# Memory read with its features as rows: the head and the first projection of a two-model decoder kernel

## The chip, the cores and the metric

The kernel runs on one core of a Trainium2 chip. The metric is the device time of one execution in microseconds (us), lower is better. The engines are TensorE (PE in the profile; PEld is its loading of stationary operands), VectorE (DVE), ScalarE (ACT), GpSimd (POOL) and SyncE (SP), each with its own instruction list, worked off in order, and joined by semaphores. Transfers (DMA) are asked for by SP, POOL or ACT and run on 16 shared transfer engines.

## What is computed

A decoder of two layers with cross-attention to a memory, followed by a second model of two layers. Sequence and memory have 256 rows of 2048 features, in float32. What the change touches is the beginning: the normed memory, its first key and value projection, and the first mixer.

```python
def first_block(x, mem, positions, norm_mix, norm_xattn, norm_ffn, norm_memory, ...):
    cos_a, sin_a = rope_tables(positions, HEAD_DIM)
    cos_i, sin_i = rope_tables(positions, IDX_DIM)
    memn = rms_norm(mem, norm_memory)            # x * rsqrt(mean(x*x) + 1e-6) * gain
    for i in range(DEPTH):
        h = rms_norm(x, norm_mix[i])
        if i % 2 == 0:
            x = x + pool_mixer(h, pool_w[ia], pool_scale[ia])     # differences to window means, then 4 group matmuls
        else:
            x = x + dsa_attention(h, attn_w_in[ib], attn_w_out[ib], cos_a, sin_a, cos_i, sin_i)
        x = x + memory_cross_attention(rms_norm(x, norm_xattn[i]), memn, xattn_w_q[i], xattn_w_kv[i], xattn_w_o[i])
        x = x + swiglu(rms_norm(x, norm_ffn[i]), ffn_w_in[i], ffn_w_out[i])
    return rms_norm(x, norm_final)
...
def memory_cross_attention(h, memn, w_q, w_kv, w_o):
    kv = (memn @ w_kv).reshape(B, M, 2, X_HEADS, X_HEAD_DIM)
    ...
```

## The kernel before

Every projection runs in units. A unit is 2 k-tiles (2 x 128 rows of a weight) by 512 columns, 512 KB. SP loads it into one of four slots of `w_raw` (`load_linear`, L368; the transfer itself is L389). ScalarE rounds it to the high part `w_hi` (`act_split`, L403), VectorE makes the rest `w_lo` (`dve_split`, L410). TensorE multiplies it with the activations, which lie turned (features as partitions) and are split in the same way as `actT_hi` and `actT_lo`: eight matmuls of 512 columns with `w_hi` (L494), four with `w_lo` (L502), for two tiles of rows. SP asks for unit v when the low part of unit v - 4 is made (L386); ScalarE splits unit v when TensorE is through with unit v - 4.

The first projection, `kv0`, has 16 units: two column blocks (b = 0, keys; b = 1, values) with 8 units each over the 16 k-tiles. Its order is `units_of` (L336): all of block 0 and then all of block 1. Both blocks accumulate in PSUM, block 0 in banks 0 and 1, block 1 in banks 2 and 3.

Memory comes with its 256 rows as partitions (`mem_s`) and is turned on TensorE by `pe_turn` (L741), in 8 chunks of 2 k-tiles (4 transposes each, L769). ScalarE scales a chunk by the gain and rounds it (`act_turn`, L786), VectorE makes the low part (`dve_turn`, L802). Chunks 0 and 1 are turned ahead of unit 0, the others two at a time behind units 0, 1 and 3 (the list `owed`, paid by `pay`). A unit j of block 0 waits for chunk j (`ready_of`).

ScalarE and VectorE have more to do beside the units of kv0; step t of their lists follows the split of unit t + 4. `act_norm_steps` (L629) and `dve_norm_steps` make the row norms: two squares with sums on ScalarE (L645), the variance on VectorE (L674), the root on ScalarE (L649), the reciprocal root on VectorE (L658 to L662). For memory they stand at steps 5, 6 and 7, for x (`mix0`) at 9, 10 and 12. `dve_angles` (L1867 to L1876) and `act_angles` (L1880) make the rotation tables, at step 7. For x the last step also scales `band` (L687), the matrix of the pool mixer. When kv0 is through, TensorE multiplies x by that band (L758 to L762), chunk by chunk, and the projection `pool` follows, with its weights by units again.

POOL asks for x in four blocks of 512 KB (L2191), each behind a unit of kv0 (units 0, 2, 4 and 6), then for band and pscale (1 MB each).

TensorE begins with two warm matmuls on zeros (L2243) and has a third between chunks 0 and 1 (L2246).

## Time and profile before

| | |
|---|---|
| median of three runs | 2965.68 us (2965.3 to 2966.76) |
| span of the profiled execution | 2964.8 us |
| TensorE busy | 2946.0 us, 99% of the span |
| VectorE, ScalarE busy | 68%, 49% |
| transferred | 549 MB, 185 GB/s in the mean |
| first matmul of unit 0 of kv0 | at 10.07 us |
| first band matmul behind kv0 | at 57.65 us |

The profile is one execution, taken on the chip. Its page gives the busy time of each engine and the chain of work that ended last; the trace behind it gives every instruction with its start, its length and, in brackets, the idle time ahead of it with what ended it. Times are in us from the span's start. TensorE's matmuls are pipelined: a matmul of 512 columns shows 0.39 us, while one follows the other after 0.227. Both executions and span are compared by differences: the span leaves 0.9 us of the median outside.

### The profile page before, as it was taken

Reading aid. Unit: us, or ns where it says so; the run is one execution under the profiler, and the core shown is the slowest. Engines: PE = TensorE matmul, PEld = TensorE weight load, DVE = VectorE, ACT = ScalarE, POOL = GpSimd, SP = SyncE. Lnnn points to the kernel's source line nnn. Section 1 sums busy time; section 2 is a strip of 40 time slices with the busy share of each in tenths; the row PEclk is TensorE's granted clock in tenths of the full one; section 3 lists DMA queues with packets and bytes.
Section 4 is the critical chain, followed back from the end, with each engine's and each line's share of the span. In section 5 each row is a group of like instructions: output and inputs, shape, how many; then the busy total and the mean of one; then the engine's idle time right before and its main releaser. Section 6 shows DMA issues by size and latency. Waiting matters only on the chain.

```text
span 2964.8 us, 38105 instructions
## 1 busy us (share of the span) xinstructions
PE 2946.0 (99%) x13686; PEld 2422.5 (82%) x13686; DVE 2020.7 (68%) x2680; ACT 1461.3 (49%) x1824; POOL 290.0 (10%) x265
## 2 busy tenths in 40 slices
PE   9999999999999999999999999999999999999999
PEld 7888888888888778888888888888788788878877
DVE  6756766766557868657667656667786687777764
ACT  6554444444445554554444444455555545455553
POOL 0110000000005431100000000003300000520000
PEclk9999999999999999999999999999999999999999
DMA  7666666666666546666666666666555555655455
GB/s 265 226 183 193 190 197 192 192 192 197 192 193 192 157 135 202 196 190 192 191 194 194 188 197 192 189 199 194 163 157 163 156 184 182 187 150 165 147 170 171
DMA packets 281234, 549.44 MB, mean 185 GB/s; under 512 B 16928, under 2 KB 19760, under 8 KB 280720
## 3 DMA queue, kind: packets, MB, share of 16 engines
q1 hardware_dynamic: 276928, 531.45, 59.0%
q0 software_dynamic: 4176, 16.26, 1.6%
q8 instruction: 82, 1.34, 0.2%
q14 instruction: 48, 0.39, 0.0%
HBM read 540.82 MB, written 6.82 MB: 185 GB/s over the span
## 4 chain that ended last, share of the span: by engine, by line
PE 96%; ACT 1%; DVE 1%; issue 1%; DMA 0%; SPq 0%; ACTq 0%
PE ps L494 24%; PE ps L1018 22%; PE ps L550 14%; PE ps L502 12%; PE ps L1025 11%; PE ps L521 7%; PE ps L1171 1%; PE ps L1238 1%; PE ps L1271 1%; ACT w_hi L403 0%; PE ps L1146 0%; DVE w_lo L410 0%; PE ps L828 0%; PE ps L769 0%; PE ps L1299 0%
## 5 line engine op out<-in xcount | busy, mean ns | idle before, releaser
L410 DVE TENSOR_TENSOR w_lo<-w_raw,w_hi 128x1024 fp32r<-128x1024 f32 x1008 | 1252.9, 1246 | 860.4 <-ACT w_hi L403 851.2
L403 ACT ACTIVATE w_hi<-w_raw 128x1024 fp32r<-128x1024 f32 x1008 | 1066.3, 1059 | 1371.3 <-PE ps L502 552.3
L1018 PE MATMUL ps<-w_hi,actT_hi 128*128 128x512 f32 x1408 | 548.1, 389 | 0.0
L1018 PE MATMUL ps<-w_hi,actT_lo 128*128 128x512 f32 x1408 | 547.8, 389 | 0.0
L550 PE MATMUL ps<-w_hi,actT_hi 128*128 128x512 f32 x960 | 387.0, 403 | 5.0 <-ACT pall L574 5.0
L1025 PE MATMUL ps<-w_lo,actT_hi 128*128 128x512 f32 x1408 | 376.3, 389 | 0.0
L550 PE MATMUL ps<-w_hi,actT_lo 128*128 128x512 f32 x960 | 374.8, 390 | 0.0
L494 PE MATMUL ps<-w_hi,hidT_hi 128*128 128x512 f32 x864 | 318.9, 390 | 0.8 <-DVE hidT_hi L1327 0.8
L1018 PEld LDWEIGHTS ps<-w_hi,actT_hi 128*128 128x128 f32 x1408 | 264.4, 188 | 54.9
L1025 PEld LDWEIGHTS ps<-w_lo,actT_hi 128*128 128x128 f32 x1408 | 264.3, 188 | 54.9
L1018 PEld LDWEIGHTS ps<-w_hi,actT_lo 128*128 128x128 f32 x1408 | 264.2, 188 | 54.7
L494 PE MATMUL ps<-w_hi,hidT_lo 128*128 128x512 f32 x736 | 286.3, 389 | 0.0
L521 PE MATMUL ps<-w_lo,actT_hi 128*128 128x512 f32 x960 | 261.9, 389 | 0.0
L550 PEld LDWEIGHTS ps<-w_hi,actT_hi 128*128 128x128 f32 x960 | 180.3, 188 | 52.1 <-issue 11.9
L502 PE MATMUL ps<-w_lo,hidT_hi 128*128 128x512 f32 x800 | 213.9, 389 | 0.0
L521 PEld LDWEIGHTS ps<-w_lo,actT_hi 128*128 128x128 f32 x960 | 180.2, 188 | 38.2
L550 PEld LDWEIGHTS ps<-w_hi,actT_lo 128*128 128x128 f32 x960 | 180.5, 188 | 35.0 <-issue 0.7
L494 PEld LDWEIGHTS ps<-w_hi,hidT_hi 128*128 128x128 f32 x864 | 161.9, 188 | 34.3 <-issue 1.1
L502 PEld LDWEIGHTS ps<-w_lo,hidT_hi 128*128 128x128 f32 x800 | 150.2, 188 | 31.3
L1076 DVE STREAM_TRANSPOSE ps<-hid 32x256 f32<-32x256 f32 x352 | 160.4, 456 | 6.3
L962 POOL COPY x<-sg 128x1024 f32 (+1 forms) x14 | 27.2, 1945 | 1402.4 <-DVE sg L942 1367.3
L494 PEld LDWEIGHTS ps<-w_hi,hidT_lo 128*128 128x128 f32 x736 | 138.1, 188 | 28.5
(311 smaller groups left out, 3169.3 us busy)
## 6 DMA issues: line engine op xcount, KB each, us to landing
w_raw<-ffn_w_in SPq DMA_DIRECT2D x352, 512.0 KB, 4.4
w_raw<-w_in SPq DMA_DIRECT2D x256, 512.0 KB, 3.7
w_raw<-ffn_w_out SPq DMA_DIRECT2D x176, 512.0 KB, 4.7
w_raw<-w_out SPq DMA_DIRECT2D x64, 512.0 KB, 4.4
w_raw<-attn_w_in SPq DMA_DIRECT2D x48, 512.0 KB, 3.8
w_raw<-xattn_w_kv SPq DMA_DIRECT2D x32, 512.0 KB, 6.5
w_raw<-attn_w_out SPq DMA_DIRECT2D x32, 512.0 KB, 3.7
w_raw<-xattn_w_q SPq DMA_DIRECT2D x16, 512.0 KB, 3.8
```

What stands on the lines that cost most here:

```text
L403: nc.scalar.activation(w_hi[:, v % NS], w_raw[:, v % NS], ACT.Copy).then_inc(w_hi_done, 1)
L410: nc.vector.tensor_tensor(w_lo[:, v % NS], w_raw[:, v % NS], w_hi[:, v % NS].bitcast(F32), ALU.subtract).then_inc(w_lo_done, 1)
L494: nc.tensor.matmul(ps[:, 2 * half + tb, 0:li.width], lhs(ks[kk], tb), w_hi[:, s, c:c + li.width], start=(j == 0 and kk == 0 and part == 0) ...
L502: mm = nc.tensor.matmul(ps[:, 2 * half + tb, 0:li.width], hi(ks[kk], tb), w_lo[:, s, c:c + li.width], start=False, stop=(j == li.units - 1 ...
L521: mm = nc.tensor.matmul(ps[:, 2 * half + tb], hi(k, tb), w_lo[:, s, kk * CB:(kk + 1) * CB], start=False, stop=(k == KT - 1))
L550: nc.tensor.matmul(ps[:, 2 * half + tb], lhs(k, tb), w_hi[:, s, kk * CB:(kk + 1) * CB], start=(k == 0 and part == 0), stop=False)
L1018: nc.tensor.matmul(ps[:, 2 * b + tb], lhs[:, k, tb * P:(tb + 1) * P], w_hi[:, s, kk * CB:(kk + 1) * CB], start=(k == 0 and part == 0), sto ...
L1025: mm = nc.tensor.matmul(ps[:, 2 * b + tb], actT_hi[:, k, tb * P:(tb + 1) * P], w_lo[:, s, kk * CB:(kk + 1) * CB], start=False, stop=(k == ...
L1076: ins = nc.vector.transpose(ps[32 * f:32 * f + 32, 4:6].rearrange("p b (k h t) -> p h (b k) t", k=2, h=TB) [:, :, :, 32 * a:32 * a + 32], ...
L1171: mm = nc.tensor.matmul(o, un["q"][h], un["k"][h], start=un["row"] is None, stop=un["row"] is None or h >= 2)
L1238: mm = nc.tensor.transpose(ps[:, psum + t // 4, (t % 4) * P:(t % 4 + 1) * P], S(n)[:, SLOT[h], kb * P:(kb + 1) * P], ident[:])
L1271: mm = nc.tensor.matmul(out, un["v"](h, kb), pt[:, kb:2, kb * 4 + h, :], start=(kb == 0), stop=(kb == 1))
```

## The change

Memory is given twice: with its rows as before (for the squares) and, as a new input `c_memT`, with its features as rows. The turned copy is loaded in 8 chunks into `memT_raw`; `act_mem` and `dve_mem` take the place of `act_turn` and `dve_turn` and read from SBUF. TensorE turns none of it, and the count of turned chunks in the waits of all later turns is lowered by 8 (`UNTURNED`). kv0 takes its units by turns, block 0 and block 1 for each pair of k-tiles. The first unit's 512 KB are two transfers with a semaphore each, and are split in two halves. The rows of memory come later, behind units 5, 7, 9 and 10, the identity behind unit 12. The gains and chunk 0 are asked for on ScalarE's queue. The norms' steps, the memory's chunks and the angles stand at other steps; three warm matmuls stand together at the beginning.

```diff
         def units_of(name, i):
+            if name == "kv0":
+                return [(b, j) for j in range(li.units) for b in range(2)]
...
-                    if v == 0:
-                        sp.dma_start(ident[:], a["c_ident"]).then_inc(ident_in, 16)
-                        sp.dma_start(mem_s[:, :, 0:SEQ], mem_rows[:, :, 0:SEQ]).then_inc(mem_first, 16)
-                        sp.dma_start(gcols[:], a["c_gcols"]).then_inc(gcols_in, 16)
-                    if v in (2, 4, 6):
-                        m = v // 2
-                        sp.dma_start(mem_s[:, :, m * CB:(m + 1) * CB], mem_rows[:, :, m * CB:(m + 1) * CB])\
-                            .then_inc(mem_in[m], 16)
+                    if 2 <= v <= 14 and v % 2 == 0:
+                        c = v // 2
+                        sp.dma_start(memT_raw[:, 2 * c:2 * c + 2], memT_cols[:, 2 * c:2 * c + 2]).then_inc(memT_in[c], 16)
                     if v >= NS:
                         sp.wait_ge(w_lo_done, v - NS + 1 + i * li.body)
...
+                    if v == 0:
+                        for kk, landed in enumerate((w_first, w_loaded[0])):
+                            sp.dma_start(dst[:, kk:kk + 1], li.w[:, k0 + kk:k0 + kk + 1, bass.ds(c0, li.width)])\
+                                .then_inc(landed, 16)
+                        continue
                     sp.dma_start(dst, li.w[:, k0:k0 + UK, bass.ds(c0, li.width)])\
                         .then_inc(w_loaded[v % NS], 16)
-                    if v == 0:
-                        sp.dma_start(mem_s[:, :, SEQ:CB], mem_rows[:, :, SEQ:CB]).then_inc(mem_in[0], 16)
+                    if v in (5, 7, 9, 10):
+                        m = (5, 7, 9, 10).index(v)
+                        sp.dma_start(mem_s[:, :, m * CB:(m + 1) * CB], mem_rows[:, :, m * CB:(m + 1) * CB])\
+                            .then_inc(mem_in, 16)
+                    if v == 12:
+                        sp.dma_start(ident[:], a["c_ident"]).then_inc(ident_in, 16)
...
             def squares(h):
                 if h == 0 and name == "mem":
-                    act.wait_ge(mem_first, 16)
-                    for b in range(4):
-                        act.wait_ge(mem_in[b], 16)
+                    act.wait_ge(mem_in, 64)
...
+        def act_mem(act, c):
+            act.wait_ge(memT_in[c], 16)
+            g = GAINS.index("mem")
+            for k in (2 * c, 2 * c + 1):
+                ins = nc.scalar.activation(actT_hi[:, k], memT_raw[:, k], ACT.Copy, scale=gcols[:, g, k:k + 1])
+            ins.then_inc(t_hi_done, 1)
+
+        def dve_mem(dve, c):
+            dve.wait_ge(t_hi_done, c + 1)
+            g = GAINS.index("mem")
+            for k in (2 * c, 2 * c + 1):
+                ins = nc.vector.scalar_tensor_tensor(out=actT_lo[:, k], in0=memT_raw[:, k], scalar=gcols[:, g, k:k + 1],
+                                                     in1=actT_hi[:, k].bitcast(F32), op0=ALU.mult, op1=ALU.subtract)
+            ins.then_inc(t_lo_done, 1)
...
             for b in range(4):
-                pool.wait_ge(w_used, 2 * b + 1)
+                pool.wait_ge(w_used, 2 * b + 2)
                 pool.dma_start(x[:, :, b * CB:(b + 1) * CB], x_rows[:, :, b * CB:(b + 1) * CB]).then_inc(x_in, 16)
...
-            for _ in range(2):
+            for _ in range(3):
                 nc.tensor.matmul(ps[:, 7], warm[:, 0:P], warm[:], start=True, stop=True)
-            pe.wait_ge(ident_in, 16)
-            pe_turn(pe, "mem", mem_s, mem_first, 16, part=(0, 1))
-            nc.tensor.matmul(ps[:, 7], warm[:, 0:P], warm[:], start=True, stop=True)
-            pe_turn(pe, "mem", mem_s, mem_in[0], 16, part=(1, 2))
-            for m in range(1, 4):
-                owed["pe"].append(((0, 1, 3)[m - 1], lambda m=m: pe_turn(pe, "mem", mem_s, mem_in[m], 16,
-                                                                         part=(2 * m, 2 * m + 2))))
             pe_linear(pe, "kv0", *xT, t_lo_done, ready_of("mem"))
...
         def _(act):
+            act.dma_start(gcols[:], a["c_gcols"]).then_inc(gcols_in, 16)
+            for c in range(1):
+                act.dma_start(memT_raw[:, 2 * c:2 * c + 2], memT_cols[:, 2 * c:2 * c + 2]).then_inc(memT_in[c], 16)
...
+            act_mem(act, 0)
+            act.wait_ge(w_first, 16)
+            nc.scalar.activation(w_hi[:, 0, 0:CB], w_raw[:, 0, 0:CB], ACT.Copy).then_inc(w_first_hi, 1)
+            act.wait_ge(w_loaded[0], 16)
+            nc.scalar.activation(w_hi[:, 0, CB:2 * CB], w_raw[:, 0, CB:2 * CB], ACT.Copy).then_inc(w_hi_done, 1)
             act_split(act, 1, first=True)
+            act_mem(act, 1)
             act_split(act, 2, first=True)
             act_split(act, 3, first=True)
...
+            norms = {t: step for name, src, at_ in (("mem", mem_s, (6, 8, 9)), ("mix0", x, (10, 11, 12)))
+                     for t, (_, step) in zip(at_, act_norm_steps(act, name, src))}
             def in_kv0(i, b, j):
+                t = 8 * b + j
+                if t % 2 == 0 and t <= 10:
+                    act_mem(act, t // 2 + 2)
+                if t in norms:
+                    norms[t]()
+                if t == 7:
+                    act_angles(act)
...
         def _(dve):
+            norms = {t: step for name, at_ in (("mem", (9, 10)), ("mix0", (12, 13)))
+                     for t, (_, step) in zip(at_, dve_norm_steps(dve, name))}
             def in_kv0(i, b, j):
+                t = 8 * b + j
+                if t == 14:
+                    dve.wait_ge(ident_in, 16)
+                    vlink(nc.vector.tensor_copy(sel[0:104], ident[0:104, 104:112]))
...
+                if t % 2 == 0 and t <= 10:
+                    dve_mem(dve, t // 2 + 2)
+                if t in norms:
+                    norms[t]()
+                if t == 7:
+                    dve_angles(dve)
+                if t == 8:
                     dve_cosines(dve)
...
+    arrays["c_memT"] = np.ascontiguousarray(g["mem"][0].T.reshape(KT, P, SEQ).transpose(1, 0, 2).reshape(P, KT * SEQ))
```

## Rows read from the trace of the kernel before

**Rows 1.** The page: busy time, share of the span and instructions of each engine.

```profile
PE 2946.0 (99%) x13686; PEld 2422.5 (82%) x13686; DVE 2020.7 (68%) x2680; ACT 1461.3 (49%) x1824; POOL 290.0 (10%) x265
```

**Rows 2.** TensorE in time: start, length, line, operands, count [idle before, releaser].

```profile
5.11 0.98 PE L769 MATMUL ps<-ident,mem_s 128*128 128x128 f32 x4
...
9.30 1.12 PE L769 MATMUL ps<-ident,mem_s 128*128 128x128 f32 x4 [2.35 <-DMA mem_s<-mem]
10.07 0.78 PE L494 MATMUL ps<-w_hi,actT_hi 128*128 128x512 f32 x1
...
17.76 1.03 PE L769 MATMUL ps<-ident,mem_s 128*128 128x128 f32 x8
18.55 0.48 PE L494 MATMUL ps<-w_hi,actT_hi 128*128 128x512 f32 x1
...
30.45 0.39 PE L494 MATMUL ps<-w_hi,actT_hi 128*128 128x512 f32 x1
...
33.17 0.39 PE L494 MATMUL ps<-w_hi,actT_hi 128*128 128x512 f32 x1
...
57.65 0.38 PE L758 MATMUL ps<-band,x 128*128 128x128 f32 x2
```

**Rows 3.** Stretches: length, busy per engine, then granted clock, DMA share, GB/s.

```profile
7.00:9.30 2.30, 0.00 (x0) 0.00 (x1) 0.88 (x2) 0.76 (x2) 0.00 (x0) 0.99 1.01 369
9.30:12.70 3.40, 3.40 (x10) 2.90 (x11) 2.47 (x4) 2.12 (x4) 0.00 (x0) 0.50 1.05 398
...
79.50:80.90 1.40, 0.03 (x1) 0.07 (x2) 1.40 (x5) 1.06 (x1) 0.00 (x0) 1.00 0.24 45
80.90:84.00 3.10, 3.10 (x18) 2.72 (x19) 2.92 (x3) 1.57 (x4) 0.83 (x1) 1.00 0.39 149
```

**Rows 4.** The same view, for the transfers of the first 24 us.

```profile
0.00:7.00 7.00, 5.49 (x10) 2.22 (x10) 0.48 (x1) 2.29 (x4) 1.46 (x6) 1.00 0.52 143
7.00:15.00 8.00, 5.70 (x25) 4.87 (x26) 4.75 (x7) 4.13 (x7) 0.43 (x1) 0.79 1.04 386
7.00:24.00 17.00, 14.70 (x68) 12.40 (x69) 13.27 (x25) 11.09 (x18) 1.44 (x2) 0.90 1.03 374
16.00:19.00 3.00, 3.00 (x19) 2.57 (x18) 2.92 (x9) 2.73 (x5) 0.00 (x0) 1.00 0.99 346
```

**Rows 5.** The page's transfers: 256 later units, KB each, median us to landing.

```profile
w_raw<-w_in SPq DMA_DIRECT2D x256, 512.0 KB, 3.7
```

**Rows 6.** ScalarE in time, columns as in rows 2.

```profile
6.20 0.84 ACT L786 ACTIVATE actT_hi<-ps,gcols 128x256 fp32r<-128x256 f32 x2 [3.96 <-PE ps L769]
8.58 1.06 ACT L403 ACTIVATE w_hi<-w_raw 128x1024 fp32r<-128x1024 f32 x1 [1.54 <-DMA w_raw<-xattn_w_kv]
...
31.68 1.90 ACT L645 ACTIVATE xn<-mem_s 128x2048 f32<-128x2048 f32 x1
...
42.98 0.37 ACT L1880 ACTIVATE sinT<-ang 128x192 f32<-128x192 f32 x1 [2.71 <-DVE ang L1876]
...
46.54 1.91 ACT L645 ACTIVATE xn<-x 128x2048 f32<-128x2048 f32 x1
...
53.30 1.28 ACT L649 ACT_TABLE_LOAD   x1
```

**Rows 7.** VectorE in time, columns as in rows 2.

```profile
7.16 0.88 DVE L802 SCALAR_TENSOR_TENSOR actT_lo<-ps,gcols,actT_hi 128x256 fp32r<-128x256 f32 x2 [5.75 <-ACT actT_hi L786]
...
40.10 0.17 DVE L1867 CAST posf<-pos 128x2 f32<-128x2 int32 x1
...
42.69 0.26 DVE L1876 TENSOR_SCALAR ang<-ang 128x192 f32<-128x192 f32 x1
...
49.52 1.23 DVE L410 TENSOR_TENSOR w_lo<-w_raw,w_hi 128x1024 fp32r<-128x1024 f32 x1 [0.74 <-ACT w_hi L403]
...
54.83 0.17 DVE L658 RECIPROCAL rr<-rt 128x2 f32<-128x2 f32 x1
...
55.83 0.91 DVE L687 TENSOR_SCALAR band<-band,rr 128x576 f32<-128x576 f32 x2
```

More of the change, by code:

```diff
@@ L196, in program @@
         x_in = sem("x_in")
-        mem_first = sem("mem_first")
+        w_first = sem("w_first")
         warm_set = sem("warm_set")
@@ L200, in program @@
         last_in = [sem("last_in0"), sem("last_in1")]
-        mem_in = [sem(f"mem_in{b}") for b in range(4)]
+        mem_in = sem("mem_in")
+        memT_in = [sem(f"memT_in{c}") for c in range(8)]
         row_in = sem("row_in")
@@ L489, in body @@
                             c = kk * li.width
+                            if us == 0 and kk == 1:
+                                pe.wait_ge(w_hi_done, 1)
                             for tb in range(TB):
@@ L2325, in _ @@
         def _(act):
+            act.dma_start(gcols[:], a["c_gcols"]).then_inc(gcols_in, 16)
+            for c in range(1):
+                act.dma_start(memT_raw[:, 2 * c:2 * c + 2], memT_cols[:, 2 * c:2 * c + 2]).then_inc(memT_in[c], 16)
             act.wait_ge(warm_set, 1)
             nc.scalar.activation(table[:], warm[:, 0:1], ACT.Copy)
[L2329 to L2331 removed]
+            act.wait_ge(gcols_in, 16)
+            act_mem(act, 0)
[3 more added lines that the diff above has]
+            nc.scalar.activation(w_hi[:, 0, CB:2 * CB], w_raw[:, 0, CB:2 * CB], ACT.Copy).then_inc(w_hi_done, 1)
             act_split(act, 1, first=True)
+            act_mem(act, 1)
             act_split(act, 2, first=True)
[L2334 removed]
             act_split(act, 3, first=True)
[L2336 to L2339 removed]
+            norms = {t: step for name, src, at_ in (("mem", mem_s, (6, 8, 9)), ("mix0", x, (10, 11, 12)))
+                     for t, (_, step) in zip(at_, act_norm_steps(act, name, src))}
             def in_kv0(i, b, j):
[L2342 to L2344 removed]
+                t = 8 * b + j
[5 more added lines that the diff above has]
+                    act_angles(act)
             copy_values = act_copy_out(act, "kv0", lambda i, b: xkv[:, :, b * CB:(b + 1) * CB], rmem, RSTD["mem"],
@@ L2419, in _ @@
             dve.wait_ge(gcols_in, 16)
-            dve_turn(dve, "mem", "mem", part=(0, 1))
+            dve_mem(dve, 0)
             dve_split(dve, 0, first=True)
-            dve_turn(dve, "mem", "mem", part=(1, 2))
             dve_split(dve, 1, first=True)
+            dve_mem(dve, 1)
             dve_split(dve, 2, first=True)
-            dve_turn(dve, "mem", "mem", part=(2, 4))
             dve_split(dve, 3, first=True)
@@ L2428, in _ @@
                 .then_inc(fing_done, 1)
-            dve.wait_ge(ident_in, 16)
-            vlink(nc.vector.tensor_copy(sel[0:104], ident[0:104, 104:112]))
-            for r in range(0, 104, 32):
-                vmark(nc.vector.tensor_copy(sel[r:r + 8], ident[r:r + 8, r:r + 8]))
-            owed["dve"] += [(1, lambda: dve_turn(dve, "mem", "mem", part=(4, 6))),
-                            (3, lambda: dve_turn(dve, "mem", "mem", part=(6, 8)))]
-            owed["dve"] += dve_norm_steps(dve, "mem") + [(7, lambda: dve_angles(dve))]
-            norm = dve_norm_steps(dve, "mix0")
-            def in_kv0(i, b, j):
-                if b == 1 and j == 0:
+            norms = {t: step for name, at_ in (("mem", (9, 10)), ("mix0", (12, 13)))
+                     for t, (_, step) in zip(at_, dve_norm_steps(dve, name))}
+            def in_kv0(i, b, j):
+                t = 8 * b + j
+                if t == 14:
+                    dve.wait_ge(ident_in, 16)
+                    vlink(nc.vector.tensor_copy(sel[0:104], ident[0:104, 104:112]))
+                    for r in range(0, 104, 32):
+                        vmark(nc.vector.tensor_copy(sel[r:r + 8], ident[r:r + 8, r:r + 8]))
+                if t % 2 == 0 and t <= 10:
[5 more added lines that the diff above has]
+                if t == 8:
                     dve_cosines(dve)
-                for at_, step in norm:
-                    if b == 1 and at_ == j:
-                        step()
             split_turns(dve, dve_split, "kv0", mid=in_kv0)
```

30 lines of the change are left out of this document (13 added, 17 removed).

## Prediction

> **What bounds the kernel now.** I read the page first. TensorE is busy 99% of the span [rows 1]: a change is worth only what it takes off TensorE's list or out of its waits. All edits lie in the head and the first projection (kv0), so next comes TensorE in order of time [rows 2]. After three warm matmuls it waits 2.35 us for memory, and the first real matmul starts at 10.07. In the steady part one unit follows the other after 2.72 us (30.45 to 33.17), all matmul. The 8 transposes at 17.76 hold the next unit back to 18.55, 0.8 us. kv0 ends, and the band matmuls of the pool mixer begin, at 57.65. Everything behind that instant is unchanged, so **the whole effect is how far the 57.65 moves**. The granted clock comes third [rows 3]: after the idle stretch from 7.0 to 9.3, 0.50 for 3.4 us, the lower of its two levels; after the idle stretch from 79.5 to 80.9 it stayed at 1.00. 3.4 us at half the clock do the work of 1.7: 1.7 us lost. Last come the transfers [rows 4, 5] and the order of the work on ScalarE and VectorE [rows 6, 7], which set when kv0 may end.
>
> The 2965.68 us are a median of three runs; the profiled execution has a span of 2964.8, so 0.9 us lie around it. I count differences on the span and add them to the median.
>
> **The change on TensorE.** Removed: 24 transposes between units, three groups of 0.8, 2.4 us. The first eight lay in the head. Start of unit 0: it needs chunk 0 of the turned memory scaled (ScalarE) and split (VectorE), and half a weight unit split. The 512 KB of first weights become two transfers, the first asked for at 0.75; chunk 0 (256 KB) is asked for on ScalarE's queue behind 80 KB of gains. The 256 KB of memory that before came second, 320 KB with the identity ahead, were in when their transposes began at 5.11 [rows 2]; the 512 KB of first weights, 912 KB with all ahead, when ScalarE's split began at 8.58 [rows 6]. Chunk 0 has 592 to 848 KB around it: in between 5.1 and 8.58, I take 6.2, nearer the first because its rows are 2 KB long and not 1 KB. Then 0.84 us on ScalarE, 0.88 on VectorE [rows 6, 7] (the SBUF source is taken as PSUM: a 128x1024 split from SBUF takes 1.06, a 128x2048 square 1.90, so 256 columns come to 0.42 each) and two hand-offs: unit 0 at 8.0, between 6.9 and 10.4. The half weights (some 0.64 by the same slope) are ready before the chunk is split, so dividing the first transfer buys little. The third warm matmul now follows the first two at once and is through before unit 0 can start. If TensorE never waited, kv0 would end at 8.0 + 16 x 2.72 = 51.5: 6.1 us earlier. That is the face value.
>
> **What now sets the end of kv0.** The band matmuls wait for the scaled band, which needs the row norms of x, and these stand at the end of a list on ScalarE and VectorE, both strictly in order. Before, the list was met just in time: squares of x at 46.54, band scaled at 56.74, TensorE there at 57.65 [rows 2, 6, 7], 0.9 us of slack. The change puts the squares of memory at steps 6 and 8, of x at 10 and 11, and six of the eight memory chunks (even steps 0 to 10) among them. From the start of the first memory square the sum, by rows 6 and 7, is: square 1.9, weight split 1.05, its low part on VectorE 1.23, angles 2.85 (40.10 to 42.95; ScalarE stands waiting for them at step 7, its table load beside), sines 0.5: **7.5**. Split 1.0, chunk 6 0.8, square 1.9, split 1.0: **4.7**. Root of memory's variance, behind VectorE's low part (1.23) and two small instructions (some 0.2 each), its table load (1.28) beside: **1.6**. Split, chunk 7, square of x, split, square of x, split: 1.0 + 0.8 + 1.9 + 1.0 + 1.9 + 1.0 = **7.6**. Low part, variance, root once more (no table load now, 1.28 saved): **1.6**. Split 1.0, low part 1.2, then reciprocal root and band scaling 1.9 (54.83 to 56.74): **4.1**. With 0.1 for hand-offs, together 27.2 us. The end of kv0 can thus not come before (first memory square) + 27.2, however fast TensorE is. Nothing here was on the path before by this much, because the squares of memory lay at 31.68 and 26 us were there to 57.65.
>
> When does the first memory square start? It stands behind unit 6 on TensorE, one split and chunk 5: 8.0 + 7 x 2.72 + 1.06 + 0.84 = 29.0, if the rows of memory are there. They come in four transfers behind the weights of units 5, 7, 9 and 10, all on SP's queue, and the square waits for all four. Ahead of the last one's end stand 11 weight units (5632 KB), 5 chunks (1280), the four (2048), ScalarE's 336 and three blocks of x from POOL's queue (1536; released after units 1, 3 and 5, so at 13 to 24 us): 10,832 KB, 11.1 million bytes. Before, 1.0 MB moved in the first 7 us (143 GB/s), then 386 GB/s to 15 us, and 374 over the whole of 7 to 24 us, with the transfer engines fully busy (shares 1.04 and 1.03) [rows 4]. With 374 to 386 the remaining 10.1 MB have moved at 34.0 to 33.1 us. Landing takes about 2 us more (512 KB of later weights take 3.7 us in the median [rows 5], of which 1.4 move them). The longer rows may save some of the slow beginning: all of it, 386 from 2 us on, would be 2.4 us; I take half, 1.2. That gives 34.8 to 33.9, and between the ends of 32.7 (no slow beginning) and 36.0 (the old one at 374) I take 34.0, **5.0 us after ScalarE gets there**. ScalarE then holds back splits and chunks 6 and 7: chunk 6 is split at 34.0 + 7.5 + 1.0 + 0.8 + 0.9 = 44.2, where TensorE wants it at 8.0 + 12 x 2.72 = 40.6, so TensorE also stops inside kv0, but the list's end comes later still: 34.0 + 27.2 = 61.2, +3.5 us against 57.65.
>
> **The clock at that point.** TensorE, through with kv0 at about 56, idles over 4 us before the band matmuls. The bounds are the idle 1.4 us that cost nothing and the idle 2.3 us that cost 1.7 [rows 3]; the stretch is longer than both, I take 1.7. The loss at the head is gone or moved, but lies ahead of the list and pays nothing.
>
> **Edits with one answer.** POOL's waits move by one unit (x asked for after units 1, 3, 5, 7): the last block is asked for at 30 and wanted by the list at 49. The identity and the small selection copies go behind the band on VectorE, where 2.5 us of split work hid the first pool chunk before; one further unit of pool time covers them. Later chunks' counters change names, not time. The first block's copy out moves from step 7 to 14, behind the last root, beside VectorE's band scaling.
>
> Sum: +3.5 + 1.7 = +5.2, 2965.7 + 5.2 = **2970.9 us**, 0.18% above, which is just inside the 0.2% (5.9 us) that a measurement of this kernel can tell from no change.
>
> The Trainium skill, DMA: Bandwidth & Descriptors, Specifications, gives one core about 358 GB/s of HBM. By it the last rows of memory would land at 7 + 10.1 MB / 358 GB/s + 2 = 37.2 us, and the sum would be an estimated +8.4. The trace speaks against it as a limit: 386 GB/s over 8 us and 398 over 3.4 us [rows 3, 4].
>
> **Rivals.**
> (a) Face value: the list fits, TensorE ends kv0 at 51.5: 2965.7 - 6.1 = 2959.6. For it: ScalarE idles several times before 31 us. Against it: 29.0 + 27.2 = 56.2 even with every transfer in time.
> (b) Transfers in time, list alone: band ready at 56.2, -1.4, and the clock's 1.7 gives it back: 2966.0; without the clock's loss and with unit 0 at 6.9, 2963.2. For it: the beginning may move its bytes far faster than before. It decides if the memory rows land before 29 us, which wants over 400 GB/s from 2 us on.
> (c) Slower: transfers share the engines worse. Where POOL's x ran beside SP's queue (16 to 19 us), the engines were 0.99 busy but moved 346 GB/s [rows 4]; now three such blocks lie inside the stretch. At 346 the rows land at 7 + 10.1 MB / 346 GB/s + 2 = 38.2, band at 65.4: +7.7 + 1.7 = +9.4, 2975.1. It decides by over 0.2% where they land after 34.6 us (34.6 + 27.2 - 57.65 + 1.7 = 5.9), which is near.
> (d) The change doesn't do what it says: chunk 0 lands last and unit 0 starts at 10 as before. Of itself nothing, since the list waits for the transfers: within 1 us of the forecast.
>
> **How the numbers follow.** Forecast with (d) (memory rows at 31 to 34.6 us): 0.43, between 2968.0 and 2971.6. Case (b): 0.13. Case (c), from its deciding point up: 0.36. Case (a): 0.08, which alone is faster by over 0.2%. So faster 0.08, same 0.56, slower 0.36. The range, 2963.0 to 2975.2, leaves out (a) and the far end of (c).
>
> **What would show it.** In the changed profile: no transposes of memory; unit 0 at about 8 us with the clock at 1.00; ScalarE idle some 5 us before the first square of memory, released by a transfer of memory rows; TensorE stopping at unit 12 for the low part of memory chunk 6, and again before the first band matmul, released by VectorE's band scaling at about 61 us; the clock at 0.50 behind it. I am wrong if that square starts at 29 (b), if the band is ready at 52 (a: then the angles or the roots overlap in a way that I added up in a row), or if the transfers run at 346 or 400 GB/s in the stretch from 7 to 33 us.

## The result

| | kernel before | changed kernel |
|---|---|---|
| median of five runs | 2965.68 us (2965.3 to 2966.89) | 2977.1 us (2975.28 to 2979.79) |
| profiled execution: span | 2964.8 us | 2973.7 us |
| first band matmul (end of kv0) | 57.65 us [rows 2] | 63.95 us |

The changed kernel is slower: ratio 1.0037, 95% interval 1.0026 to 1.0049, or 11.4 us. The forecast was 2970.9 us and "no change" (by its own measure of 0.2%) as the likeliest; both were wrong, and the time lies 1.9 us above the range.

TensorE is as full as in [rows 1]; the page's first row of the changed kernel (busy us, share of the span, instructions):

```profile
PE 2946.0 (99%) x13654; PEld 2420.2 (81%) x13654; DVE 2021.5 (68%) x2680; ACT 1460.8 (49%) x1824; POOL 289.1 (10%) x265
```

So only the order of events tells. TensorE in time; columns: start us, duration, engine, line, operation, tiles and shape, then the idle time before it and what ended it. These are all its waits of over 0.3 us between the warm matmuls and the pool.

```profile
7.87 0.47 PE L508 MATMUL ps<-w_hi,actT_hi 128*128 128x512 f32 x1 [1.78 <-DVE actT_lo L764]
25.30 0.47 PE L508 MATMUL ps<-w_hi,actT_hi 128*128 128x512 f32 x1 [0.84 <-DVE actT_lo L764]
31.39 0.47 PE L508 MATMUL ps<-w_hi,actT_hi 128*128 128x512 f32 x1 [0.41 <-DVE actT_lo L764]
37.49 0.47 PE L508 MATMUL ps<-w_hi,actT_hi 128*128 128x512 f32 x1 [0.38 <-DVE actT_lo L764]
47.77 0.77 PE L508 MATMUL ps<-w_hi,actT_hi 128*128 128x512 f32 x1 [4.55 <-DVE actT_lo L764]
63.95 0.49 PE L787 MATMUL ps<-band,x 128*128 128x128 f32 x2 [2.65 <-DVE band L699]
```

The head is as promised: unit 0 at 7.87, no transposes. The face value would be the end of kv0 at 51.4. Then TensorE waits for low parts of memory chunks, 4.55 us at unit 12, and 2.65 us for the scaled band. Against [rows 2] the 2.2 us won at unit 0, the clock's 1.7 there and the transposes' 2.4 have become a loss of 6.3.

ScalarE of the changed kernel, same columns, answers to [rows 6]:

```profile
22.04 1.06 ACT L412 ACTIVATE w_hi<-w_raw 128x1024 fp32r<-128x1024 f32 x1 [4.05 <-DMA w_raw<-xattn_w_kv]
...
28.14 1.06 ACT L412 ACTIVATE w_hi<-w_raw 128x1024 fp32r<-128x1024 f32 x1 [3.29 <-DMA w_raw<-xattn_w_kv]
...
34.24 1.06 ACT L412 ACTIVATE w_hi<-w_raw 128x1024 fp32r<-128x1024 f32 x1 [3.29 <-DMA w_raw<-xattn_w_kv]
...
36.00 1.90 ACT L657 ACTIVATE xn<-mem_s 128x2048 f32<-128x2048 f32 x1
...
44.01 0.36 ACT L1909 ACTIVATE sinT<-ang 128x192 f32<-128x192 f32 x1 [2.81 <-DVE ang L1905]
...
59.66 0.20 ACT L661 ACTIVATE rt<-nv 128x2 f32<-128x2 f32 x1 [1.37 <-DVE nv L686]
```

Three times ScalarE stands 3 to 4 us for weights; in between comes a round of two weight units, a chunk, a block of memory's rows and a block of x, every 6.1 us. The first memory square starts at 36.00, 4.3 us later than in [rows 6]. VectorE's band scaling, the last link, is at 62.97 against 55.83 in [rows 7].

SyncE asks for the weights of unit 10 and, right behind them, for the last block of memory's rows:

```profile
24.39 0.37 SPq L394 DMA_DIRECT2D w_raw<-xattn_w_kv  x1
24.80 0.47 SPq L398 DMA_DIRECT2D mem_s<-mem  x1
```

The trace has the weights landed 9.8 us after their request, at 34.2, and the rows 10.8 us after theirs, at 35.6. So rows and ScalarE are ready for the first square within 0.4 us of each other.

Stretches of the changed kernel (length, busy time per engine, granted clock, DMA share, GB/s), answering to [rows 3] and [rows 4]:

```profile
0.00:7.00 7.00, 4.63 (x6) 1.74 (x6) 0.64 (x2) 2.66 (x5) 1.46 (x6) 1.00 0.65 203
7.00:15.00 8.00, 7.13 (x31) 5.93 (x32) 6.51 (x9) 5.54 (x8) 0.71 (x1) 1.00 0.92 322
15.00:24.00 9.00, 9.00 (x41) 7.47 (x40) 4.11 (x5) 4.09 (x8) 0.72 (x1) 1.00 1.02 375
24.00:32.00 8.00, 6.75 (x30) 5.01 (x29) 5.06 (x8) 3.66 (x5) 1.42 (x3) 1.00 1.05 387
32.00:40.00 8.00, 7.62 (x34) 5.98 (x33) 2.46 (x5) 4.89 (x7) 0.54 (x1) 1.00 1.05 399
40.00:48.00 8.00, 3.45 (x16) 2.59 (x15) 6.06 (x15) 5.19 (x7) 0.54 (x1) 0.88 1.03 390
...
46.10:52.90 6.80, 5.13 (x12) 4.10 (x13) 4.42 (x8) 6.64 (x10) 0.00 (x0) 0.50 0.75 231
63.95:70.00 6.05, 6.05 (x51) 5.97 (x52) 4.91 (x12) 3.91 (x10) 0.00 (x0) 1.00 0.79 230
...
2827.90:2831.30 3.40, 3.40 (x12) 2.25 (x12) 1.23 (x1) 1.28 (x3) 0.00 (x0) 0.50 0.74 205
```

The transfer engines are full from 15 to 48 us, and not quite (0.92) from 7 to 15. The clock fell to 0.50 in the wait at unit 12, which cost nothing in this execution, since TensorE waited again before the band; there it stayed at 1.00. It fell once more at 2827.9, after TensorE had stood 1.80 us. The kernel before has the same stop, ended at 2819.22 (1.78 us), and kept its clock.

**Where the 11.4 us are.** Spans differ by 8.9: 6.3 at the first band matmul, 0.8 at one stop at 1205 us, 1.6 at 2828, the rest too small to place. The other 2.5 are a matter of which execution was profiled: later runs show 1.8 to 1.9 us outside the span (here 2975.51 - 2973.7), so the profiled execution of before, with 2964.8, took about 2966.7, near the top of these five runs and not the median, and that of the changed kernel is 1.6 below its median.

### The profile page after: what moved, and what is told of

It reads as the page before. It is cut to its first block, busy times and chain, and to the rows that moved or that the text cites. A ratio compares the mean times of both kernels' runs of the same rounds, so it can differ in the third digit from the quotient of the medians.

```text
span 2973.7 us, 38040 instructions
## 1 busy us (share of the span) xinstructions
PE 2946.0 (99%) x13654; PEld 2420.2 (81%) x13654; DVE 2021.5 (68%) x2680; ACT 1460.8 (49%) x1824; POOL 289.1 (10%) x265
## 4 chain that ended last, share of the span: by engine, by line
PE 94%; DVE 2%; ACT 2%; DMA 1%; issue 1%; SPq 0%; ACTq 0%; DVEq 0%
PE ps L508 23%; PE ps L1047 21%; PE ps L564 14%; PE ps L516 12%; PE ps L1054 11%; PE ps L535 7%; DMA w_raw<-xattn_w_kv 1%; PE ps L1200 1%; DVE w_lo L419 1%; ACT w_hi L412 1%; PE ps L1267 1%; PE ps L1300 1%; PE ps L857 0%; PE ps L1175 0%; PE ps L1328 0%
## 5 line engine op out<-in xcount | busy, mean ns | idle before, releaser
L508 PE MATMUL ps<-w_hi,actT_hi 128*128 128x512 f32 (+1 forms) x416 | 161.2, 388 | 8.0 <-DVE actT_lo L764 8.0
```

What stands on the lines that cost most here:

```text
L508: nc.tensor.matmul(ps[:, 2 * half + tb, 0:li.width], lhs(ks[kk], tb), w_hi[:, s, c:c + li.width], start=(j == 0 and kk == 0 and part == 0) ...
```

## The experiments

Two theories. **List**: the band comes late because of the order of ScalarE's and VectorE's work between the first memory square and the band. **Transfers**: it comes late because 2 MB more are fetched through full transfer engines. Edits are to the changed kernel unless said otherwise. The kernel before was run along each time, with medians of 2965.26 to 2966.68; ratios are to it, and since the batches ran on different chips, the ratios compare runs of different batches best. Rows come from one execution of each kernel, whose time can lie some us from the median.

**Angles at step 2.**

```
-                if t == 7:
+                if t == 2:
                     act_angles(act)     # dve_angles likewise; dve_cosines 8 -> 3
```

> The angles and sines move from step 7 to step 2, where VectorE and ScalarE stand idle in the changed kernel; no byte is moved. Theory List (the list of ScalarE and VectorE from the first square of memory to the scaled band sets the end of kv0): the stretch from the split at 38.85 us to the split at 44.53 us shrinks by 4.6 us (the wait of 2.81, the sines 0.5, the table load 1.28 that is beside the wait), the wait of 4.55 us at unit 12 goes below 1, the first band matmul comes at 59.3 us instead of 63.95, and the time is 4 to 5 us below the changed kernel's: 2972.5. Rival Transfers (the weights' and chunks' landings alone set it, the list follows them): the first square stays at 36.0 and the first band matmul moves by less than 1.5 us: 2976.

Measured: 2978.02 us, ratio 1.0038 (1.0025 to 1.0051). ScalarE, then TensorE, then a stretch:

```profile
28.28 0.36 ACT L1909 ACTIVATE sinT<-ang 128x192 f32<-128x192 f32 x1 [2.84 <-DVE ang L1905]
35.65 1.06 ACT L412 ACTIVATE w_hi<-w_raw 128x1024 fp32r<-128x1024 f32 x1 [3.10 <-DMA w_raw<-xattn_w_kv]
```

```profile
63.62 0.79 PE L787 MATMUL ps<-band,x 128*128 128x128 f32 x2 [4.20 <-DVE band L699]
```

```profile
63.40:77.10 13.70, 13.48 (x56) 12.81 (x57) 6.75 (x16) 4.64 (x11) 0.00 (x0) 0.50 0.33 110
```

The list lost its 2.8 us at step 7 and the band came 0.3 earlier. The stop merely moved to step 2; low parts came late there, so SyncE (SP) asked late for the next weights, and the list's start went to 37.4. Then the clock stayed at 0.50 for 13.7 us behind the band: against the kernel before, the shift of equal matmuls grew from 6.0 to 12.5 us. This speaks against List alone, but the edit itself moved the start of the list; the run with the angles apart, below, is nearly free of that (36.43).

**Memory's rows not loaded.**

```
-                    if v in (5, 7, 9, 10):
...
+                if name == "mem":
+                    nc.scalar.activation(out[:, h].rearrange("p (k t) -> p k t", k=8), memT_raw[:, 0:8], ACT.Square,
+                                         accum_out=ss[:, h:h + 1]).then_inc(sq_done, 1)
+                    return
```

> The rows of memory are not loaded at all (2 MB less); the two squares of memory are taken over half of the turned copy instead, with the same 2048 columns each, so the list keeps its length. Left out with it: the right norm of memory. Theory Transfers-start-the-list: three of the four blocks of rows lie ahead of unit 10's weights, 1.57 MB at 386 GB/s are 4.1 us, so the first square starts at 31.9 instead of 36.0, the first band matmul at 59.9, the time is 4 us below the changed kernel's: 2973. Rival (the list starts when TensorE is through with unit 6, whatever the bytes): first square within 1 us of 36.0, time 2976 to 2977.

**Both edits.**

> The angles at step 2 and no rows of memory loaded (the squares taken over the turned copy; the right norm of memory is left out). Theory List plus Transfers: both gains add, first square at 31.9, first band matmul at 55.2, time 8 to 9 us below the changed kernel's: 2968.5. Rival (only one of the two is binding): no better than the better of the two runs before by more than 1 us. If TensorE's own work were the bound, the first band matmul would come at 7.9 + 43.5 = 51.4.

Measured: 2973.78 us, ratio 1.0023 (1.0014 to 1.0033), and 2971.87 us, 1.0017 (1.0008 to 1.0027). ScalarE's first square and TensorE of the first, then TensorE of the second with the stretch behind it:

```profile
31.37 1.90 ACT L654 ACTIVATE xn<-memT_raw 128x2048 f32<-128x2048 f32 x1
```

```profile
58.30 0.79 PE L787 MATMUL ps<-band,x 128*128 128x128 f32 x2 [4.25 <-DVE band L699]
```

```profile
57.47 0.79 PE L787 MATMUL ps<-band,x 128*128 128x128 f32 x2 [3.92 <-DVE band L699]
```

```profile
56.20:69.90 13.70, 12.43 (x53) 12.04 (x54) 7.75 (x19) 5.69 (x12) 0.00 (x0) 0.50 0.42 116
```

Without the rows the band is 5.6 us earlier and kv0 almost without waits (one of 0.42, then none). But the band is still ready only where the kernel before has it, and TensorE stands some 4 us for it. In the first kernel the list decides: from the square at 31.37 to the band it takes 26.9 us, with no wait for weights in it. (Its profiled execution took 2969.75 us, 4.0 below the median of this kernel.) In the second the list is shorter by the angles, but the band gains only 0.8 us, because ScalarE stands 2.09 and 1.80 us for weights again. The second kernel's matmuls are 0.18 us ahead of the kernel before at the first band matmul and 5.8 behind it after the stretch at 0.50. Each theory explains a part.

**The norm of x first.** Angles at step 2; x asked for after units 0, 1, 3, 4, squares at steps 7 and 8; memory's rows behind the weights of units 10 to 13, squares at 11 and 12.

> Everything is computed. The angles at step 2; x asked for after units 0, 1, 3 and 4, its squares at steps 7 and 8 and its root at 9, its band scaled at 10; the rows of memory behind units 10 to 13 and their squares at 11 and 12, the root at 13. Theory List: the band is scaled by about 40 us, nothing of the list stands between TensorE and the band, weights and chunks land in time because only x competes early (2.1 MB in place of 4.2): kv0 ends at 51.4 to 53 us and the time is 2960 to 2962, 4 to 6 us below the kernel before. Rival (the bytes of the turned copy are too many even so): units 6 to 10 wait for weights as in the changed kernel and the first band matmul comes after 56 us, time above 2964.

Measured: 2969.93 us, ratio 1.0010 (1.0001 to 1.0019). TensorE:

```profile
8.26 0.77 PE L508 MATMUL ps<-w_hi,actT_hi 128*128 128x512 f32 x1 [2.57 <-DVE actT_lo L764]
...
52.80 0.76 PE L508 MATMUL ps<-w_hi,actT_hi 128*128 128x512 f32 x1 [3.11 <-DVE actT_lo L764]
```

No wait for the band is left. The loss has moved into kv0: chunk 7, 3.11 us, since weights came late again. The clock was at 0.50 behind both of these stops. The time is 7.2 us below the changed kernel's and not below that of the kernel before.

**Angles ahead of everything**, alone and with x first:

```
             nc.vector.memset(warm[:], 0.0).then_inc(warm_set, 1)
+            dve_angles(dve)             # sines at step 1, cosines at step 2
             dve.wait_ge(gcols_in, 16)
```

> The changed kernel, but VectorE makes the angles before everything else, while it waits for the gains (about 4.5 to 7.4 us), and ScalarE takes the sines at step 1. Unlike an edit that puts them at step 2, no low part of the weights stands behind them, so no later weights are asked for late. List: the first memory square stays at 36.0 (rows of memory land there), the list behind it is shorter by the 2.8 us that ScalarE stood for the angles and the 0.5 of the sines, so the first band matmul goes from 63.95 to about 60.5, and the time to about 2973.6. Transfers: what the list gives up is taken by waits for weights behind 36 us; band at 63 or later, 2976 or more. Unit 0 starts up to 0.9 us later than 7.87 (angles in front of the first low part), which pays nothing because TensorE waits later anyway. If the wait ahead of the band stays near 4 us with the granted clock falling behind it, 2 to 6 us come on top.

> As the run with the angles ahead, and the norm of x comes before that of memory: x is asked for after units 0, 2, 4, 6, its squares stand at steps 8 and 9, its root at 10, the band at 11; the rows of memory go behind the weights of units 12 to 15, their squares at steps 11 and 12, root at 13. Everything is computed. Order: the end of the transfers and the list no longer stand before the band; nothing but single waits under 1 us in kv0, first band matmul at 52 to 54, the face value of the change: 2960 to 2962. Transfers: the 2 MB of the turned copy are too many for kv0 in any order; waits of TensorE in kv0 of 3 us or more together, first band matmul at 56 or later, 2964 or more.

Measured: 2980.69 us, 1.0050 (1.0037 to 1.0064), and 2978.42 us, 1.0042 (1.0029 to 1.0056). VectorE of the second, and its TensorE:

```profile
8.70 0.17 DVE L1896 CAST posf<-pos 128x2 f32<-128x2 int32 x1 [7.29 <-DMA pos<-c_pos]
```

```profile
12.48 0.76 PE L508 MATMUL ps<-w_hi,actT_hi 128*128 128x512 f32 x1 [6.00 <-DVE actT_lo L764]
70.85 0.77 PE L508 MATMUL ps<-w_hi,hidT_hi 128*128 128x512 f32 x1 [7.49 <-DVE hidT_lo L831]
```

A mistake of mine that teaches something: the 1 KB of positions, asked for at 1.97, was there only at 8.7, beside the big first transfers, and unit 0 started 4.6 and 4.7 us late. The second kernel's other rows are still of use. From 12.48 TensorE runs without a stop to the first band matmul at 57.84, so x first does take the band off the list. But memory's norm is now late: ScalarE's copy out of the first block waits for it and stands ahead of the pool's first turned chunk, 7.49 us.

**TensorE held busy** with four warm matmuls before unit 12 and two before the band.

> The changed kernel with six more of the matmuls that warm TensorE at the start, into a PSUM bank that is free: four in the 4.55 us wait before unit 12, two in the 2.65 us wait before the band. They add nothing to the result. Clock: the executions of the changed kernel lie between 2975.3 and 2979.8 because the granted clock falls at the band in some of them; with TensorE held busy the clock stays at 1.00 there, the times lie within 2 us of each other and at or below 2975.5. Waits alone: the clock has no part in it, the time stays at 2977 with the same spread, or above by what the six matmuls overrun their waits. The first band matmul at 63.9 either way, since the list sets it.

Measured: 2976.89 us (2973.64 to 2979.32), ratio 1.0037 (1.0024 to 1.0051). TensorE and a stretch:

```profile
62.02 0.49 PE L790 MATMUL ps<-band,x 128*128 128x128 f32 x2 [1.97 <-DVE band L702]
```

```profile
62.90:69.70 6.80, 6.80 (x35) 6.80 (x33) 3.86 (x11) 3.11 (x7) 0.00 (x0) 0.50 0.59 180
```

Inconclusive: the spread is as wide as before, and the clock fell here after 1.97 us of idle, where the changed kernel kept it after 2.65. The first memory square started at 35.09 here, released by the rows of memory after 0.51 us: which of the two comes last, ScalarE or the rows, changes from kernel to kernel.

**First weights in one transfer again**, one part of the change undone.

> The changed kernel with its first weights in one transfer of 512 KB again (one of the three parts of the change undone; the two halves are still split one by one). Unit 0 starts at 7.9 to 8.6 instead of 7.87, since it then waits for the whole unit and not for half. List and transfers: nothing behind it moves, first band matmul at 63.9, 2977 within 1.5 us.

Measured: 2978.59 us, ratio 1.0045 (1.0029 to 1.0060). Unit 0 at 9.33 after 2.56 us of idle, band at 64.99. Halving the first transfer buys 1.5 us at unit 0, more than the 0.7 expected, and nothing at the end that these runs can tell (the intervals overlap).

**Angles apart**: VectorE at step 2, sines at step 4, cosines at step 5.

> The changed kernel; VectorE makes the angles at step 2, ScalarE takes the sines only at step 4 and VectorE the cosines at step 5, so that neither engine stands for the other and unit 0 keeps its place (in the run with the angles ahead of everything, the positions landed at 8.7 us and unit 0 went to 12.5; in the run with both at step 2, ScalarE stood 2.84 us). List: the first memory square stays near 36.0 and the list behind it loses 3.3 us, band at 60.6, 2973.7 (as the bands in the runs differ by what the clock does, 2972 to 2976). Transfers: VectorE's 2.85 us at step 2 still delay low parts and so SP's next requests; memory rows land later by as much as the list is shorter, band at 63 or later, 2976 or more.

Measured: 2978.36 us, ratio 1.0031 (1.0020 to 1.0042). TensorE and ScalarE:

```profile
63.10 0.80 PE L787 MATMUL ps<-band,x 128*128 128x128 f32 x2 [3.36 <-DVE band L699]
```

```profile
43.73 1.06 ACT L412 ACTIVATE w_hi<-w_raw 128x1024 fp32r<-128x1024 f32 x1 [3.39 <-DMA w_raw<-xattn_w_kv]
```

Neither engine stands for the other now, and unit 0 is in its place. Yet the band is only 0.9 us earlier: where ScalarE stood for the angles, it now stands for weights. This is the cleanest answer to the list alone. It is given by the place of the band and not by the time: in this execution (2979.39 us) another 2.9 us are lost behind the band and 4.4 at a stop at 1209 us, at both places with the granted clock at 0.50.

**Angles apart, x first, a fourth warm matmul.**

> As the run with the angles apart, and: the norm of x ahead of that of memory (x asked for after units 0, 1, 3, 4, squares at steps 8 and 9, root at 10; memory's rows behind the weights of units 12 to 15, squares at 11 and 12, root at 13), and a fourth warm matmul, so that TensorE is idle under 1.2 us before unit 0. Everything is computed. Order: unit 0 at 8.0 with the clock at 1.00, waits in kv0 under 1.5 us together, first band matmul at 52 to 54, no wait over 3 us for the first turned chunk of the pool; 2960 to 2963. Transfers: too many bytes before the band in any order; waits in kv0 of 3 us or more, band at 56 or later or the pool's first unit late by as much, 2964 or more.

Measured: 2974.95 us, ratio 1.0025 (1.0016 to 1.0034). Transfers won: chunk 7 late by 4.52 us at unit 14, and 4.30 at the pool's first unit for the same reason as above.

**The kernel before with 2 MB more.** Eight transfers of 256 KB as the changed kernel makes them, into SBUF that nobody reads.

```
+                    if 2 <= v <= 16 and v % 2 == 0:
+                        sp.dma_start(again[...], mem_rows[...]).then_inc(again_in, 16)
```

> The kernel before, untouched but for 2 MB more on SP's queue: eight transfers of 256 KB with rows of 2 KB, behind the weights of every second unit as the changed kernel asks for its turned copy, into SBUF that nobody reads (memory's rows a second time). It has the old order, transposes and list. Transfers: these bytes alone move the first band matmul from 57.65 by 3 us or more, 2969 or more, with waits for weights on ScalarE that the kernel before doesn't have. List: the bytes fit into the transfers' slack (shares of 0.72 to 0.94 from 24 to 56 us), band within 1 us of 57.65, 2966 to 2967.5: then the order of the list, and not the bytes, makes the changed kernel slow.

Measured: 2967.72 us, ratio 1.0004 (0.9995 to 1.0013). Stretches, and ScalarE:

```profile
24.00:32.00 8.00, 8.00 (x41) 6.66 (x40) 5.74 (x12) 4.94 (x9) 0.71 (x1) 1.00 1.04 374
...
40.00:48.00 8.00, 7.95 (x36) 6.27 (x35) 4.36 (x16) 5.26 (x10) 0.54 (x1) 1.00 1.04 389
```

```profile
32.95 1.90 ACT L654 ACTIVATE xn<-mem_s 128x2048 f32<-128x2048 f32 x1
```

The transfer engines are as full as in the changed kernel, the first memory square comes 1.3 us later than in [rows 6], the first band matmul 0.5 us later, at 58.19, and the time hardly moves (1.0 us, not told from zero). So bytes by themselves aren't the loss; bytes that somebody waits for are. Here the needed rows still come first.

**Memory's rows early**, behind the weights of units 4 to 7, its norm at steps 5 to 7; and the same with **angles apart**, x one unit earlier, a fourth warm matmul.

> The changed kernel with the rows of memory behind the weights of units 4, 5, 6 and 7 instead of 5, 7, 9 and 10, and the norm of memory at steps 5, 6 and 7 instead of 6, 8 and 9, nearer to where the kernel before has it. Bytes and everything else unchanged. Place of the rows: the first memory square goes from 36.0 to 27 to 30, memory's norm is off the list before the squares of x, and the first band matmul goes from 63.95 to 57 to 59 (waits for weights of units 6 to 9 take some of it); 2967 to 2971. Transfers: what the rows gain the weights and chunks behind them lose, so TensorE waits in units 6 to 10 for 5 us or more and the band stays at 61 or later; 2974 or more.

> As the run with the rows early, and the angles apart (VectorE at step 2, sines at step 4, cosines at 5), x asked for one unit earlier, its squares at steps 9 and 10, root at 11, and a fourth warm matmul at the start. Place and list: band ready before TensorE has ended kv0, which ends at 53 to 56 with waits of 2 to 4 us in kv0; 2962 to 2966, at or just below the kernel before. Transfers: band at 58 or later, 2968 or more: then no order of this list gains what the transposes gave.

Measured: 2972.89 us, ratio 1.0021 (1.0012 to 1.0030), and 2970.16 us, 1.0013 (1.0004 to 1.0022). TensorE of the first, then of the second:

```profile
27.02 0.47 PE L508 MATMUL ps<-w_hi,actT_hi 128*128 128x512 f32 x1 [2.52 <-DVE actT_lo L764]
36.62 0.77 PE L508 MATMUL ps<-w_hi,actT_hi 128*128 128x512 f32 x1 [3.92 <-DVE actT_lo L764]
...
63.18 0.49 PE L787 MATMUL ps<-band,x 128*128 128x128 f32 x2 [1.47 <-DVE band L699]
```

```profile
27.95 0.77 PE L508 MATMUL ps<-w_hi,actT_hi 128*128 128x512 f32 x1 [3.30 <-DVE actT_lo L764]
...
59.79 0.49 PE L787 MATMUL ps<-band,x 128*128 128x128 f32 x2 [0.57 <-DVE band L699]
```

What the rows gain, the weights and chunks behind them lose: the waits have gone forward into units 6 and 8, and the first memory square is still at 36.08, now behind late weights. The total falls by 4.2 us (its interval still touches that of the changed kernel) and, with the shortened list, by 6.9, and stays above the kernel before.

**That kernel without the rows.**

> The run with the rows early and the angles apart, but memory's rows are not loaded at all: the squares of memory are taken over the first half of the turned copy, so memory's norm, and all that is scaled with it, is not the right one; the work on the engines is the same. 2 MB of 15 MB are gone. Bytes that are waited for: without them neither weights nor chunks come late, and with the list shortened kv0 runs through: waits in kv0 under 1 us, first band matmul at 51.5 to 53.5, 2960 to 2962, the face value. List: ScalarE's and VectorE's work alone holds the band at 56 or later, 2965 or more, and the bytes were not the last obstacle.

Measured: 2963.74 us, ratio 0.9992 (0.9983 to 1.0001). TensorE, and a stretch:

```profile
42.15 0.47 PE L504 MATMUL ps<-w_hi,actT_hi 128*128 128x512 f32 x1 [1.30 <-DVE actT_lo L764]
53.84 0.49 PE L787 MATMUL ps<-band,x 128*128 128x128 f32 x2 [0.53 <-DVE band L699]
```

```profile
7.90:53.80 45.90, 44.11 (x193) 35.89 (x192) 31.81 (x58) 36.16 (x49) 3.96 (x6) 1.00 0.95 335
```

6.4 us for the rows alone (2970.16 - 2963.74; 6.2 by the two ratios). TensorE waits 1.8 us in all, the clock never falls, the band is 3.8 us ahead of [rows 2]. With memory fetched once and the list short, 3.8 of the 6.1 us of the face value are there at the band; 2.5 arrive in the median, and the interval just reaches no change.

**The norm from the turned copy**, all computed: GpSimd squares and adds the chunks, two small matmuls after unit 13 add over the features.

> Everything is computed, and memory's rows are not loaded: the norm of memory is taken from the turned copy. GpSimd, idle in kv0, squares each chunk as it lands and adds it up (two instructions of 128x512 for each of eight chunks, one of 128x256 at the end); two small matmuls after unit 13 add over the features; ScalarE loses the two squares of memory (4.2 us of its list). Else as the run with the rows early and the angles apart: x's squares at steps 9 and 10, root 11, memory's root at 13, four warm matmuls. Bytes and list: 2 MB less are waited for and the list is shorter than in the run without rows, so the first band matmul comes at 52 to 54 and the time is 2961 to 2964, below both kernels. Against it: GpSimd's squares take more than 2.7 us for each chunk, so that its requests for x (behind them on its queue) and memory's norm come late; band at 56 or later, or the first block's copy out and the pool's first unit late, 2966 or more.

Measured: 2972.3 us, ratio 1.0021 (1.0012 to 1.0030). VectorE, then GpSimd:

```profile
33.53 2.45 DVE L420 TENSOR_TENSOR w_lo<-w_raw,w_hi 128x1024 fp32r<-128x1024 f32 x1
...
37.38 0.98 DVE L1920 TENSOR_SCALAR cosT<-cosT 128x192 f32<-128x192 f32 x1
```

```profile
34.97 2.16 POOL L2228 TENSOR_TENSOR accm<-accm,sqm 128x512 f32<-128x512 f32 x1
37.21 1.04 POOL L2226 TENSOR_TENSOR sqm<-memT_raw 128x512 f32<-128x512 f32 x1
```

The warning in that expectation held, but by another way. GpSimd needs up to 3.6 us for a chunk and still asks for x in time. VectorE's splits, though, take up to 2.45 us beside it instead of 1.23, low parts come late (ScalarE also stands up to 3.37 us for weights), and TensorE waits 2.67 and 2.17 us in kv0 and 1.69 in the pool, where memory's norm is late too. No kernel that computes everything came below the kernel before.

## Why the prediction failed, step by step

- **Head and transposes: right.** Unit 0 at 7.87 (forecast 8.0), the clock at 1.00, units 2.72 apart until the first late chunk. The idle 1.78 us before unit 0 did not cost the clock in this execution; in five of the experiments stops of 1.9 to 2.6 us there did. Case (d) is ruled out. Only "dividing the first transfer buys little" was wrong: undone, it moved unit 0 by 1.5 us.
- **The list: right.** From the first memory square to the first band matmul 27.95 us, forecast 27.2. TensorE's stop at unit 12 and the release by VectorE's band scaling came as told, though TensorE stood 2.65 us at the band, not over 4.
- **"ScalarE gets there at 29.0 ... rows land at 34.0": the step that failed.** The square started at 36.00, and both arrivals had been set too early. The rows landed at 35.6. I had set ScalarE's arrival by TensorE's pace, but weights and chunks come on the same queue as the rows: ScalarE stood 4.05, 3.29 and 3.29 us for weights, and one split and chunk 5 come between the last of these waits and the square. So it came at 36.00, and the square itself waited for nothing. Rows at 34.0 would have gained nothing here, and ScalarE at 29.0 only 0.4 us: the sum had both wrong, and should have put the weights of unit 10 (34.24) and 1.8 us of work beside the rows. Without the rows in the queue ScalarE still came at 31.37, not at 29.0. The square is 2.0 of the 2.8 us by which the band was missed; the list is 0.75.
- **The rate: too high by some 4%, and not as case (c) had it.** The sum took 374 to 386 GB/s from 7 us on; over 7 to 35.6 us the transfers moved 365 in the mean. The gap lies from 7 to 15 us (322 GB/s, the engines busy 0.92), where SyncE held requests back for low parts of VectorE: it asked for nothing between 4.6 and 9.05 us. From 15 to 48 us they ran at 375 to 399 GB/s, not 346, with x beside them. The better beginning was worth about what the sum gave it (1.2 us): 1.42 MB by 7 us against 1.0 before, 1.1 us at 365. The lower rate is 1.1 us of the 1.6 by which the rows were later than 34.0; most of the rest is that I took 34.0, near the low end of 33.9 to 34.8. Case (c)'s condition, rows landing after 34.6 us, was thus met without its mechanism. The Trainium skill's figure in DMA: Bandwidth & Descriptors, Specifications (about 358 GB/s for one core), is exceeded by the trace here from 15 to 48 us, as in the forecast; that the estimate from it, +8.4, is close to the 8.9 of the spans is chance, since it holds 1.7 for the clock that did not come at the band and nothing of the 2.6 behind it.
- **The clock: it did not fall at the band in the profiled execution of the changed kernel, so the 1.7 us were not paid there.** In the experiments it fell behind the stop at the band in six executions, for 3.4, 6.8 or 13.7 us, and cost 1.7 us (angles ahead of everything) to 6.5 (angles at step 2); in the first two kernels without rows 2.3 and 6.0. So the price was right once and too small five times.
- **"Everything behind that instant is unchanged": wrong by 2.6 us of the span**, of which 1.6 are a granted clock that fell at 2828 us, after a stop that both kernels have.
- **The time around the span** was read from the median and not from the profiled execution: 1.9 us, not 0.9. With the band 2.8 us later than told, 2.6 behind it and 2.5 from the choice of executions, and without the clock's 1.7, the forecast's +5.2 become the +11.4 that were measured.
- **Cases (a) and (b)** fell with the square at 36. The run that comes nearest to (a), without the rows and with the shortened list, shows that it wanted both of these together; the first run with both, with the angles at step 2, did not reach it.

What stays open: why the granted clock falls in one execution and holds in another after nearly the same stop, and so how much of the changed kernel's spread of 4.5 us is the clock. (The kernel before spreads by 1.6 us in the five runs beside it, but by 4.5 and 6.0 in the 27 and 23 runs of two later batches, so the spread by itself says little.) The order by turns was not undone by itself.

## What to carry to other kernels

When an edit trades work on an array for more bytes, ask not whether the engines have a free share but who waits for the bytes: 2 MB that nobody waited for cost 1.0 us (not told from zero), 2 MB that stood ahead of a long list cost 6.4. With one queue full, every transfer on it was late here (weights of unit 10 and rows both landed about 10 us after their requests), so forecast the arrival of the work in front of the late item by the queue too, not by the engine that is fast. A long list in strict order behind such an item is to be shortened together with the bytes; either alone left TensorE standing at the band, 3.36 us with the angles apart and 4.25 without the rows.

## What the runs showed that I had not expected

- Behind the stop at the band the clock stayed down for very different times: 13.7 us at 0.50 with TensorE busy 13.48 of them, after 4.20 us of idle; in another kernel 6.8 us after 4.25. The matmuls there are narrow (128 and 16 columns); that this is the reason is not shown. The same stop of 1.8 us, 2.8 ms into the kernel, cost the clock in two of the seventeen profiled executions and in the others not.
- A transfer of 1 KB, asked for at 2 us beside the first large ones, needed 6.7 us (4.7 in the kernel before, where fewer bytes moved at the start): its size alone does not set the time.
- GpSimd's additions of two SBUF operands and VectorE's splits slow each other: 1.23 to 2.45 us for the split, 0.26 to 0.98 for a small scaling, 1.28 to 2.17 for GpSimd's addition. The Trainium skill, GPSIMD Engine Reference, Specifications, says that GpSimd's SBUF interfaces are shared with VectorE and contend with its instructions that run in a 2-port perf mode or have two SBUF inputs; the 2.45 us of the split, which has two, agree. The small scaling has one, and no run shows its mode.
